# Head pairs in the mLSTM steps and key-group pairs in the prompt attention of a two-layer decoder step

**Profile.** One profiled execution on the slowest core, in us unless ns is written; L12 is line 12 of the kernel. 1 busy time (PEld: TensorE's weight loads), 2 busy tenths in 40 slices (PEclk: granted clock), 3 DMA queues, 4 the chain that ended last, 5 costly groups with the idle time before them and its releaser, 6 DMA issues. The chain is left out here.

```text
span 1556.7 us, 25139 instructions
## 1 busy us (share of the span) xinstructions
PE 1258.7 (81%) x8795; PEld 922.2 (59%) x8795; DVE 627.5 (40%) x1811; ACT 382.8 (25%) x855; POOL 239.0 (15%) x365
## 2 busy tenths in 40 slices
PE   5799993576789956988899975897876399999990
PEld 4799981333756636777677753796674245454440
DVE  3834356434266611343444432645456312121115
ACT  2000015310045511433444432010612211111112
POOL 2000000000400042442434400000000311211113
PEclk7899996566589967999999986798989699999995
DMA  6134424301660089386878745020635356655615
GB/s 174 40 82 92 117 84 167 99 0 23 181 245 1 1 174 235 113 218 186 222 206 211 210 116 154 27 81 1 216 89 230 130 204 233 230 200 194 235 46 178
DMA packets 180839, 219.81 MB, mean 141 GB/s; under 512 B 78200, under 2 KB 150888, under 8 KB 173640
## 3 DMA queue, kind: packets, MB, share of 16 engines
q1 hardware_dynamic: 151784, 154.51, 33.0%
q0 software_dynamic: 24832, 61.94, 12.7%
q10 hardware_dynamic: 4128, 2.10, 0.8%
HBM read 219.30 MB, written 41.60 MB: 168 GB/s over the span
## 5 line engine op out<-in xcount | busy, mean ns | idle before, releaser
L2756 PE MATMUL bank<-wgu,memtok 128*128 128x512 f32 x384 | 171.3, 600 | 1.8 <-DVE memtok L2959 1.8
L2756 PEld LDWEIGHTS bank<-wgu,memtok 128*128 128x128 f32 x384 | 73.7, 193 | 94.8 <-issue 94.8
L1622 POOL DMA_DIRECT2D rawc<-in_cache_nsa_kv x128 | 75.2, 588 | 166.9 <-PE bank L1805 147.2
L1680 DVE COPY ZTs<-bank 128x512 f32<-128x512 f32 x64 | 44.1, 690 | 112.1 <-PE bank L1734 112.1
L260 PE MATMUL bank<-h_high,w_low 128*128 128x272 f32 x384 | 82.3, 297 | 7.9 <-DVE w_low L220 4.0
L2778 PE MATMUL bank<-wdn,yT 128*128 128x512 f32 x192 | 86.5, 593 | 1.5 <-DVE yT L2964 0.9
L260 PE MATMUL bank<-h_low,w_high 128*128 128x272 f32 x384 | 81.0, 293 | 0.0
L260 PE MATMUL bank<-h_high,w_high 128*128 128x272 f32 x384 | 79.9, 290 | 0.0
L2964 DVE COPY yT<-bank 128x256 f32<-128x256 f32 x24 | 10.2, 424 | 148.4 <-PE bank L2766 148.4
L260 PE MATMUL bank<-n_high,w_low 128*128 128x272 f32 x256 | 56.7, 304 | 16.4 <-DVE n_low L370 9.8
L1622 POOL DMA_DIRECT2D ring<-in_cache_nsa_kv x112 | 65.8, 587 | 14.3 <-issue 6.9
(11 more groups left out here) (579 smaller groups left out, 2445.2 us busy)
## 6 DMA issues: line engine op xcount, KB each, us to landing
kv<-in_cache_nsa_kv SPq DMA_DIRECT2D x256, 128.0 KB, 3.4
wgu<-in_exp_w_gate SPq DMA_DIRECT2D x24, 1024.0 KB, 4.8
wgu<-in_exp_w_up SPq DMA_DIRECT2D x24, 1024.0 KB, 7.0
wdn<-in_exp_w_down SPq DMA_DIRECT2D x24, 1024.0 KB, 4.9
rawc<-in_cache_nsa_kv POOLq DMA_DIRECT2D x128, 128.0 KB, 3.6
ring<-in_cache_nsa_kv POOLq DMA_DIRECT2D x112, 128.0 KB, 4.1
rows_dram<-zrow POOLq DMA_DIRECT2D x24, 512.0 KB, 15.6
ring<-in_w_in SPq DMA_DIRECT2D x44, 256.0 KB, 3.7
```

What stands on the lines that cost most here:

```text
L1622: return eng.dma_start(dst[64 * half:64 * half + 64, :, :, :].rearrange("p a c n -> p a (c n)"), cache[bass.ds(page, 1), :, :, kinds, :].r ...
L1680: copy(ZT[:, :, :, 8 * j:8 * j + 8], z_bank(j)[:, :].rearrange("p (u n c) -> p u c n", u=4, c=16)).then_inc(z_out[who], 1)
L2756: mm = pe.matmul(gemm_big[n % 2][:, :].rearrange("p (m f) -> p m f", m=2), XT[:, n % 2, k, :], w[:, :, k, :], start=(k == 0), stop=(k == K ...
```

**Timings so far.**

| what | value |
|---|---|
| time, median of 3 runs (lowest to highest) | 1558.63 us (1553.68 to 1559.81) |
| profiled execution: own time, span | 1558.44 us, 1556.7 us |
| busy over the span | TensorE 1258.7 us (81%), its weight loads 922.2, VectorE 627.5 (40%), ScalarE 382.8 (25%), GpSimd 239.0 (15%) |
| 290 to 300 us (ahead of the mLSTM steps) | TensorE busy 6.71 of 10, its granted clock 0.50 |
| 300 to 310, 310 to 320, 320 to 330 us (mLSTM steps) | granted clock 0.70, 0.66, 0.82 |
| 330 to 340 us (first finish) | TensorE 2.04, VectorE 7.64 of 10, clock 0.50 |
| 450 to 500 us (prompt attention steps) | TensorE 50.00 (278 products), weight loads 32.57, VectorE 33.59, ScalarE 28.09 of 50, clock 1.00 |
| 500 to 550 us (the same) | TensorE 49.80 (279 products), VectorE 33.62, ScalarE 29.22, clock 1.00 |

**Reference program.**

```python
def mlstm_chunkwise(q, k, v, i_pre, f_pre, C0, n0, m0):
    ...
        s = jnp.einsum('bhtd,bhsd->bhts', qc, kc) * jnp.exp(log_d - m_t[..., None])
        num = jnp.einsum('bhts,bhse->bhte', s, vc) + w_carry[..., None] * jnp.einsum('bhed,bhtd->bhte', C, qc)
        den = jnp.sum(s, axis=-1) + w_carry * jnp.einsum('bhd,bhtd->bht', n, qc)
        h = num / jnp.maximum(jnp.abs(den), jnp.exp(-m_t))[..., None]
    ...
def band_attend(q, k, v, qpos, kpos, slopes):        # and the selected blocks alike, for the prompt
    s = jnp.einsum('bcqgrd,bckgd->bcgrqk', q, k).astype(F32) * HEAD_DIM ** -0.5
    ...
    s = s - slopes[None, None, :, :, None, None] * dist.astype(F32)[None, :, None, None]
    pr = masked_softmax(s, mask[None, :, None, None])
    return jnp.einsum('bcgrqk,bckgd->bcqgrd', pr, v.astype(F32))
def nsa_merge(pt, o_cmp, o_slc, o_win):
    ...
    o = g[:, :, 0] * o_cmp + g[:, :, 1] * o_slc + g[:, :, 2] * o_win
```

**Modification.** In the mLSTM block a step takes one key tile of two heads (8 steps), each head with its own score bank, exponentials and limits. The scores of the two heads stand one behind the other (rows 0 to 63 and 64 to 127 of the array), then both heads' numerators and both denominators (columns 0 to 63 and 64 to 127). The products of the samples and those of `emrow` move ahead of the steps. In the prompt attention a step takes both key groups (32 steps); `qz` goes, and scores and compressed scores are products over 64 rows. TensorE's order in step m is: scores of m + 2, values of m - 1, turned tiles of m. The maximum is taken as a minimum of the negated sum, which drops an instruction; one reciprocal serves both groups. Buffers go two pairs deep instead of four steps, and the first two maxima stand inside the chain of the compressed scores. `zrow`, `vw` and `sg` lie in other memory.

```diff
-            steps = [(h, kt) for h in range(MLH) for kt in range(QT)]
+            steps = [(k, kt) for k in range(2) for kt in range(QT)]
...
                     def scores(n):
+                        k, kt = steps[n]
+                        for j in range(2):
+                            if n:
+                                pe.wait_ge(w_ready, 2 * n - 1 + j)
+                            pe.matmul(work[1 + j][:, 0:TP - P * kt], pT[head_rows[j], T_K + k, P * kt:P * kt + P],
+                                      pT[head_rows[j], T_Q + k, P * kt:TP], start=True, stop=True).then_inc(s_ready, 1)
...
+                        pe.wait_ge(w_ready, 2 * n + 2)
                         ends = dict(start=(kt == 0), stop=(kt == QT - 1))
-                        pe.matmul(gemm_big[0][o:o + HD, P * kt:TP], tok[:, kt, TV + k, o:o + HD], w, **ends)
-                        pe.matmul(gemm_big[1][o:o + HD, P * kt:TP], const("ones")[:, 0:HD], w, **ends)\
-                            .then_inc(pv_done, 1)
...
+                        for j in range(2):
+                            pe.matmul(gemm_big[0][head_rows[j], P * kt:TP], tok[:, kt, TV + k, head_rows[j]],
+                                      W[:, n % 2, j, 0:TP - P * kt], **ends)
+                        for j in range(2):
+                            mm = pe.matmul(gemm_big[1][head_rows[j], P * kt:TP], const("ones")[:, 0:HD],
+                                           W[:, n % 2, j, 0:TP - P * kt], **ends)
+                        mm.then_inc(pv_done, 1)
...
-            qz = ring[:, :, :, :].rearrange("p u k c -> p (u k c)").rearrange("p (g r t) -> p g r t", g=G, r=REP)
...
-            Pb = t6("Pb", [P, 4, TP])
-            PT = t6("PT", [P, 2, TP])
+            Pb = t6("Pb", [P, 2, G, TP])
+            PT = t6("PT", [P, 2, G, TP])
...
-                        pe.matmul(work[n % 4][:, 0:P * qt + P], qz[:, g, r, P * qt:P * qt + P],
-                                  pT[:, (T_KS, T_KW)[br], 0:P * qt + P],
-                                  start=True, stop=True).then_inc(s_mm, 1)
...
+                        if m >= 2:
+                            pe.wait_ge(s_max, 2 * m - 2)
+                        for g in range(G):
+                            pe.matmul(work[2 * (m % 2) + g][:, 0:L], pT[group_rows[g], T_NQ + r, P * qt:P * qt + P],
+                                      pT[group_rows[g], (T_KS, T_KW)[br], 0:L], start=True, stop=True).then_inc(s_mm, 1)
...
+                        pe.wait_ge(pt_out, 2 * m + 2)
                         for kt in range(qt + 1):
-                            mm = pe.matmul(y[HD * g:HD * g + HD, P * qt:P * qt + P],
-                                           tok[:, kt, TOKKV + 3 + 2 * br, HD * g:HD * g + HD],
-                                           PT[:, n % 2, P * kt:P * kt + P], start=False,
-                                           stop=(n % PER_R == PER_R - 1 and kt == qt), skip_group_check=True)
+                            for g in range(G):
+                                mm = pe.matmul(y[group_rows[g], P * qt:P * qt + P],
+                                               tok[:, kt, TOKKV + 3 + 2 * br, group_rows[g]],
+                                               PT[:, m % 2, g, P * kt:P * kt + P], start=False,
+                                               stop=(m % PER_R == PER_R - 1 and kt == qt), skip_group_check=True)
...
+                    for m, (r, br, qt) in enumerate(pairs6):
+                        if m + 2 < len(pairs6):
+                            scores(m + 2)
+                        if m:
+                            values(m - 1)
+                        for g in range(G):
+                            pe.wait_ge(d_ready, 2 * m + g + 1)
+                            if m:
+                                pe.wait_ge(pt_out, 2 * m - 1 + g)
+                            for kt in range(qt + 1):
+                                mm = pe.transpose(gemm_small[g][:, P * kt:P * kt + P],
+                                                  Pb[:, m % 2, g, P * kt:P * kt + P], ident)
+                            mm.then_inc(pt_mm, 1)
...
+                    def weights(m):
+                        L = P * pairs6[m][2] + P
+                        for g in range(G):
+                            act.wait_ge(s_max, 2 * m + g + 1)
+                            act.activation(Pb[:, m % 2, g, 0:L], Pb[:, m % 2, g, 0:L], ACT.Exp,
+                                           bias=stat[:, m % 2, 0, g:g + 1], scale=-1.0,
+                                           accum_out=stat[:, m % 2, 2, g:g + 1]).then_inc(p_exp, 1)
...
+                        if m >= 2:
+                            dve.wait_ge(pt_mm, 2 * m - 2)
+                        for g in range(G):
+                            dve.wait_ge(s_mm, 2 * m + g + 1)
+                            dve.tensor_tensor_reduce(Pb[:, m % 2, g, 0:L], work[2 * (m % 2) + g][:, 0:L],
+                                                     tab[:, REP * g + r, TP - L:TP], -1.0, 3e38, ALU.add, ALU.min,
+                                                     stat[:, m % 2, 0, g:g + 1]).then_inc(s_max, 1)
...
+                    for m, (r, br, qt) in enumerate(pairs6):
+                        dve.wait_ge(p_exp, 2 * m + 2)
+                        c.step(dve.reciprocal(stat[:, m % 2, 3, :], stat[:, m % 2, 2, :]))
+                        for g in range(G):
+                            h = 8 * (br + 1) + REP * g + r
+                            dve.tensor_scalar(Pb[:, m % 2, g, 0:P * qt + P], Pb[:, m % 2, g, 0:P * qt + P],
+                                              stat[:, m % 2, 3, g:g + 1], gate_p[:, qt, h:h + 1], ALU.mult, ALU.mult)\
+                                .then_inc(d_ready, 1)
+                        if m + 2 < len(pairs6):
+                            top(m + 2)
```

More of the change, by code:

```diff
@@ L851, in build @@
             cols = t4("cols", [P, QT + 1, 2, MLH])
-            sg = t4("sg", [P, 2, NT])
+            sg = pT[:, T_O:T_O + 2, :]
             wcb = t4("wcb", [P, 2, TS])
@@ L866, in build @@
             vws = t4("vws", [TS, MLH, HD + 1])
-            em = t4("em", [P, NT])
+            em = t4("em", [P, 2, NT])
             dd = stdt
-            ax, ones4, fx = emrow, dd[0:MLH, :], em[0:MLH, :]
+            ax, ones4, fx = emrow, dd[0:MLH, :], em[0:MLH, 0, :]
             db = t4("db", [HD + 1, MLH, NB])
@@ L881, in build @@
             samp_mm, samp_e, samp_w, qw_ready = (sem(f"ml_{n}") for n in ("samp_mm", "samp_e", "samp_w", "qw"))
-            steps = [(h, kt) for h in range(MLH) for kt in range(QT)]
+            samp_done = sem("ml_samp_done")
+            steps = [(k, kt) for k in range(2) for kt in range(QT)]
+            head_rows = [slice(0, HD), slice(HD, 2 * HD)]
+            mb_bank = (work[0], work[3])
             raw = yT[:, 4:6, :].rearrange("p k n -> p (k n)")[:, 0:1024].rearrange("p (j k a d) -> p j k a d", j=2, k=4, a=2)
@@ L975, in _ @@
                     pe.wait_ge(cols_out, 2)
-                    def scores(n):
-                        h, kt = steps[n]
-                        k, o = h // 2, HD * (h % 2)
[L980 to L990, removed]
@@ L992, in _ @@
-                    scores(0)
-                    for n, (h, kt) in enumerate(steps):
-                        k, o = h // 2, HD * (h % 2)
+                    for k, bank in enumerate((gemm_big[1], work[3])):
+                        pe.matmul(bank[:, :], const(f"pair{k}", MLH), emrow[:, 0:TP], start=True, stop=True)
+                        mm = pe.matmul(gemm_small[k][:, 64:64 + TS], const(f"pair{k}", MLH), emrow[:, TP:NT],
+                                       start=True, stop=True)
+                    mm.then_inc(fin_mm, 1)
@@ new lines, in limits @@
+                    def limits(k):
+                        if k:
+                            pe.wait_ge(e_ready, 2 * QT * k)
+                        for j in range(2):
+                            if k == 0 and j == 1:
+                                pe.wait_ge(em_out, 1)
+                            pe.matmul(mb_bank[j][:, 0:TP], const(f"head{2 * k + j}", MLH), mx[:, 0:TP],
+                                      start=True, stop=True).then_inc(mb_ready, 1)
+                    def scores(n):
+                        k, kt = steps[n]
[4 more added lines that the diff above has]
+                                      pT[head_rows[j], T_Q + k, P * kt:TP], start=True, stop=True).then_inc(s_ready, 1)
@@ new lines, in _ @@
+                    limits(0)
+                    pe.wait_ge(samp_w, 1)
+                    scores(0)
+                    pe.wait_ge(qw_ready, 1)
+                    for h in range(MLH):
+                        k, o = h // 2, HD * (h % 2)
+                        num = gemm_small[0][o:o + HD, TS * k:TS * k + TS]
+                        den = gemm_small[1][o:o + HD, TS * k:TS * k + TS]
+                        pe.matmul(num, toks[:, TV + k, o:o + HD], Ws[:, h, :], start=True, stop=False)
+                        for b in range(NB):
```

(181 more changed lines are left out.)

52 lines of the change are left out of this document (10 added, 42 removed).

**Predicted.** Both changed stages were taken to wait on TensorE, its products using half the array or followed by another kind. Savings of 16 + 9 + 23 = 48 us, taken down a little, gave 1513 us, range 1490 to 1538.

**Effect.** The kernel now needs 3.2% less time.

The changed kernel takes 1505.31 us (median of 4 runs, 1501.63 to 1512.47) against 1556.29 us for the kernel before on the same chip: 51.0 us less. The ratio is 0.9677, with a 95% interval of 0.9633 to 0.9720. The forecast was 1513 us, 1490 to 1538.

What follows compares the result with a forecast made beforehand.

Steps and rivals of the forecast that it cites:

- What paired halves are worth shows in a later stage: Later stage alternating row halves: 57 ns per 64x128 product, against 151 ns for values staying on one column half.
- The mLSTM stage was forecast to save 16 us: mLSTM steps on TensorE: halving what pairs gives about 45 instead of 62.5 us, 16 saved.
- VectorE's finish: mLSTM steps: TensorE stands still 8.6 us while VectorE finishes a head pair; this was to stay in series.
- the sampling products: mLSTM stage: some 8 us of sampling products were to stay in series.
- Ahead of the loop 9 us were forecast: Attention before its loop: two copies go and 13.8 us of products roughly halve; about 11 saved, less 2.
- the 2 us set against it for the two early maxima: Attention before its loop: two early maxima put into that chain were to cost 2 us.
- A pair in the loop: Attention loop: a pair was put at 2.7 us, 86 in all, saving 23 from 110 us.
- The ring that was named: Attention loop: VectorE was to wait for each pair's turned tiles before the next maximum; a pair put at 2.7 us.
- the sum of 48 us: Whole kernel: savings of 16 + 9 + 23 us, taken down a little for the depth of only two pairs.
- The way to the slower side: Column halves don't overlap, loop clock drops to half, pair 4.2 us not 3.5: about 1574 us; chance of slower 0.02.
- The fear: Attention loop: gaps in TensorE's work drop its granted clock to half, as 0.50 in sparse stretches.

**Why the prediction was right, and where its terms were off.**

**The cause.** The kernel became faster, 1556.3 to 1505.3 us, because TensorE now works on two products at a time, one in each half of its array. With everything of the change in place, but both members of each pair in the same half, the attention loop took 119.2 us (117.8 before, 90.4 changed), and the mLSTM stage 77.2 us (77.9 before, 63.1 changed). So without the overlap nothing is left of the loop's gain of 27.4 us, and 0.7 of the mLSTM stage's 14.8. A further 6.8 us stand between the compressed scores and their turned tiles: their products took 7.0 us where they had taken 13.8. I count them to the same cause; no run took that overlap away alone. The remaining 5.8 us ahead of them are the two copies of queries that went (5.7 us on VectorE).

**"What paired halves are worth shows in a later stage" was the right reading.** The forecast took 57 ns for an instruction of products that alternate row halves from a later stage, and let column halves do the same. The values went from 151 to 77 ns each by their busy time (24.5 us for 320), and to 132 (42.3 us) with both groups in one half. So the part of the fall from 151 to 132 is not overlap, and alone it didn't shorten the loop. The Trainium skill, "TensorE: Matmul & The Clock Gate", Part 3, says that products placed in different row or column groups of the array run at the same time. This trace agrees for both kinds: the scores of two groups, four instructions of 512 columns, stand in 1.13 us, and one group's two in 1.12 before; the values of two groups with three key tiles, twelve instructions, stand in 0.88 us, and one group's six in 0.87 before.

**The mLSTM stage was forecast to save 16 us and saved 14.8, by terms that missed on both sides.** The forecast put the steps, 62.5 us from the first scores to the start of the last product for the limits, at about 45; that is 17.5 less, though 16 was written. They took 43.6 (303.44 to 347.04), 18.9 less. VectorE's finish stayed in series, as forecast (TensorE stood for 9.0 us at it, 8.6 before), and the sampling products took 11 us at the lower clock, not 8: from 300 to 320 us the granted clock was 0.50, where it had been 0.70 and 0.66. The step that was left out is what moved ahead of the steps: from the first turned columns to the first scores it is 11.6 us now and was 6.4, since the products of `emrow` and a second head's limits stand there, at a clock of 0.50. That took 5.2 us back. Behind the steps 1.2 us were saved. That the stage came out near 16 is in part the luck of these two.

**Ahead of the loop 9 us were forecast and 12.6 came** (5.8 for the copies, 6.8 for the products). Two terms were off. The forecast's own figures, 5.7 us of copies and half of 13.8, come to 12.6, where it wrote about 11. And the 2 us set against it for the two early maxima failed: VectorE took 5.9 us from its first sum on the compressed scores to the start of their turned tiles, with the maxima among them or not (400.28 to 406.19, and 428.49 to 434.39 before). The first two filled its wait for ScalarE's exponential, the second two ran beside the turned tiles.

**A pair in the loop was forecast at 2.7 us and took 2.7** (86.0 us for 32 pairs, from 409.68 to 495.67). The ring that was named is the one that holds it: in 70 us VectorE waited 21.2 us for a pair's turned tiles. The saving was put at 23 us and was 27.4. Between the same two points, the first turned tile and the last values, the kernel before took 112.3 us (439.01 to 551.27), not the 110 taken from a count of instructions, and what stands around them fell from 5.5 us to 4.4. The forecast's own figures, 110 less 86, give 24 and not 23.

**Taking the sum of 48 us down to 45 was the last step that failed.** It was done for the buffers of only two pairs, which were in the 2.7 us already. The three stages came to 54.8 us, against that sum of 48; the stretch behind the loop took 3.5 us more than before, and the medians differ by 51.0. No cause was found for the 3.5: over all kernels tried here that stretch took 1003.8 to 1012.0 us.

**The way to the slower side didn't come.** Column halves overlap, and the granted clock stayed at 1.00 from 420 to 490 us although TensorE was busy for 62.54 of these 70 us and no longer for all of them. The fear had a ground: with the values of a pair put group after group, TensorE was busy for 1.39 and 1.15 us of 2 from 494 to 498, and the clock was 0.50 from 498 to the loop's end at 507.

**The other explanations.** That the gain comes from half as many handoffs, a dropped sign flip on VectorE and one reciprocal for two groups falls: without overlap these gave 224 instructions of TensorE in 40 us of the loop, where the kernel before had 220 and the changed kernel 294. Nor is the new order of TensorE needed for the gain: with the turned tiles ahead of the last values again the kernel took 1502.4 us (1501.3 to 1506.6), not slower than 1505.3 (1501.6 to 1512.5). With the mLSTM part alone it took 1541.8 us, 14.0 under before, about what its stage saves in the whole change (14.8).

**What to carry to other kernels.**

Where products use 64 rows or give 64 columns, put two independent ones side by side in the two halves of the array: it was worth 42 us here. A zero-filled operand that widens a product to 128 rows costs its fill and takes the room of a second product. When TensorE is what fills a loop, fewer waits and fewer small instructions on the other engines give nearly nothing (2% here), and once it is no longer full, look for the ring of engines that sets the pace instead.

**What the runs showed of the hardware that was not expected.**

Products in different column halves overlap even when they don't alternate. With all of one group's values ahead of the other's, 8 instructions stood in 0.66 us, as when alternating (1.09 in the same half), and 12 in 1.14 us (0.88 alternating, 1.52 in the same half); over the loop an instruction took 96 ns, where it took 77 alternating and 132 in the same half. So the order of loops is a poor way to take overlap out of an experiment, and the same half for both is a good one.

A lead of 4 us at the end of the loop, from the turned tiles put first, was still 3.7 us at 553 us and was gone by the end of the block of the samples' attention that follows, and the span ended at the same 1504.6 us. Why that block gives it back was not tried.

A change of the kind of product has a gap of its own. The view of the timeline shows 0.17 us of "issue" ahead of the weight loads when TensorE goes to the scores of the changed kernel, with 64 rows, and ahead of the values of the kernel before, with 64 columns:

```profile
441.68 0.30 PEld L1423 LDWEIGHTS bank<-pT 64*128 64x128 f32 x4 [0.17 <-issue]
```

```profile
462.49 0.63 PEld L1436 LDWEIGHTS bank<-PT,tok 128*64 128x64 f32 x6 [0.17 <-issue]
```

From its scores to its turned tiles, both of 128x128, the kernel before shows none in 40 of 54 places from 450 to 550 us, and 0.24 in the other 14. The Trainium skill, "TensorEngine Tiling (Array Packing)", Key Properties, says that changing the tiling mode drains TensorE; the trace agrees with it by these 0.17 us, but does not show that the drain is what fills them.
